# The SiLU of two gates cut into halves, the last head's transposes in another bank, and earlier row transposes

## The chip, the cores and the metric

One core of a Trainium2 chip. The metric is the device time of one execution, in microseconds (us). The core's engines run side by side, each through its own instruction stream, and meet at semaphores: TensorE (PE; its weight loads PEld), VectorE (DVE), ScalarE (ACT), GpSimd (POOL), and SyncE (SP), whose stream issues the DMAs. TensorE writes only to PSUM, which has eight banks of 128x512 fp32.

## The reference

A two-layer decoder trunk on 512 rows of 1024 columns in fp32. The change lies in layer 0 and at its end:

```python
proj = h @ w_in_even[i]
(qa, ka, va, ga, qi, ki, wi, qb, kb, vb, gb, lr) = _split(proj, EVEN_SPLIT)
...
o_a = dsa_attention(...)                                # 8 heads of 64, softmax over chosen keys
o_a = o_a.reshape(B, S, A_W) * jax.nn.silu(ga)
...
o_b = gla(...); o_b = o_b * lax.rsqrt(jnp.mean(o_b * o_b, axis=-1, keepdims=True) + EPS)
o_b = o_b.reshape(B, S, B_VW) * jax.nn.silu(gb)
x = x + jnp.concatenate([o_a, o_b], axis=-1) @ w_out_even[i]
```

Layer 1 (a gated causal convolution of width 31, LayerNorm, an output projection) and the last RMSNorm follow.

## The kernel before

Rows are handled in TB = 4 tiles of 128. A product with fp32 weights is three products of split operands: each weight tile `w_raw` is cut into `w_hi` (ScalarE, `split_hi`, L884) and `w_lo` (GpSimd, `split_lo`, L678, or in quarters, L687), and the activations into `hT_hi` and `hT_lo`. The weights come in "slots" of 1 MB, numbered in the order of use. Slots 12 and 13 (S_GB) make the gate of head group B, slots 14 and 15 (S_GA) the gate of group A, slots 16 to 22 (S_OE) the output projection of layer 0, whose product is made from seven combinations of quarters ("late b", "late a", "s1", ...; `mixed_unit`, L2209).

**Attention** runs as 32 steps, step n being row tile n // 8 and head n % 8. On TensorE the steps lie between the gate projections of slots 12 to 15: half a row tile of projection (six matmuls, L1886), the transposes of step n's probabilities (`prob_transpose`, L2103), and after every second step the products of the last two steps with the values (`pv`, L2116) and the logits of the next two (`qk_pair`, L2091). What a step passes through, in order:

- TensorE writes the logits of step n to bank 4 + n % 2; VectorE adds the bias and mask that GpSimd has made (L710), keeps the result in `r_g` and takes the row maximum (`logits`, L1439, semaphore `logit_ready`), then its negative (L1443, `max_ready`);
- ScalarE takes the exponential with the sum of each row (`soft`, L930 and its accumulator read; `prob_ready`);
- TensorE transposes it, in one to four blocks of 128, into bank 6 (L2103, `probT_done`); VectorE copies bank 6 to SBUF (L1462, `probT_ready`); the next step's transposes wait for that copy; `pv` accumulates a row tile's eight heads in bank 7, which VectorE empties once a row tile (`empty_oa`, L1451).

**The gates.** ScalarE empties the gate projection of each row tile from its bank into `gate_b` (which is `r_vb`, 128x2048) or `gate_a` (`r_qkb`, 128x2048), L895. ScalarE holds one table of functions at a time; the exponential and SiLU need different ones, and a switch is an instruction of its own, ACT_TABLE_LOAD. The SiLU of the whole `gate_b` is one instruction (L1029) behind the last row tile of slot 13, ahead of `split_hi` of slot 16 and of the exponential of step 18. The SiLU of row tiles 0 to 2 of `gate_a` is one instruction (L1031) after the last exponential; row tile 3 gets its SiLU while its bank is emptied. VectorE multiplies `gate_b` in at steps 20 to 23 (L1479) and `gate_a` at the end (L1490 for row tiles 0 to 2, L1495 for row tile 3).

**The hand-over to the output projection.** After the last `pv`, TensorE transposes the gated rows (`quad_transposes(chunk, tile, bank)`, L2163, eight transposes into two banks): group B's late and early row tiles into banks 0 to 3, then group A's early ones into banks 4 and 5, and later group A's late ones. The banks 0 to 3 have held the gate projections of slots 14 and 15: row tiles 1, 2 and 3 of group A's gate were in banks 0, 1 and 2. ScalarE takes the high halves of what was transposed (L1043, L1049) and a copy (L1045), VectorE the low halves (L1525, L1512), and `mixed_unit` begins with "late b", whose three passes of four matmuls (high by high, high by low weights, low by high) want these in turn.

## Time and profile before

| | us |
|---|---|
| median of three timed runs | 503.53 (502.63 to 504.79) |
| the profiled execution, its own time | 501.69 |
| its span, first to last instruction | 500.0 |
| granted TensorE clock, mean | 0.998 of full speed |

In the profiled execution TensorE is busy for 97% of the span, VectorE for 74%, GpSimd for 68% and ScalarE for 51%. Matmul ends in the trace are modelled and overlap the next start, so a busy TensorE is not TensorE at its peak. A row of a timeline gives start and duration in us, engine, line, operation, output<-inputs, shapes and count, and in brackets how long the engine stood idle before it and what ended the wait.

### The profile page before, as it was taken

The page shows a single profiled execution, that of the slowest core. Times are in us where ns is not written, and L with a number is a line of the kernel's source. Part 1 is how long each engine was busy: PE and PEld are TensorE (multiplying, and loading weights), DVE is VectorE, ACT ScalarE, POOL GpSimd, SP SyncE. Part 2 cuts the span into 40 slices and gives each one's busy share as a digit, 9 for nine tenths or more (in the row PEclk, how much of TensorE's full clock was granted, in tenths as well). Part 3 has the DMA queues.
Part 4 walks back from the last instruction along what each step waited for, and adds up shares of the span by engine and source line. Part 5 has one row for each costly group of instructions (what it writes and reads, how often), then busy time and mean ns, then how long its engine had stood idle before and what let it go on. Part 6 is the DMA issues. An engine that isn't in the chain of part 4 may idle for free.

```text
span 500.0 us, 8573 instructions
## 1 busy us (share of the span) xinstructions
PE 483.6 (97%) x3263; PEld 386.6 (77%) x3263; DVE 371.7 (74%) x770; ACT 253.0 (51%) x416; POOL 337.7 (68%) x207
## 2 busy tenths in 40 slices
PE   7999999999999999799999999999999999999994
PEld 6877888788888787677778879887777778778883
DVE  3797699676996547558596373999999999858814
ACT  6735744241241433724486546557666656448203
POOL 5370759769984286657439937869999999940601
PEclk9999999999999999999999999999999999999999
DMA  8347243376448122202281433608877672411004
GB/s 279 109 153 274 86 140 114 72 269 235 175 182 288 50 85 85 86 1 85 84 340 43 126 84 86 168 23 190 191 190 184 176 194 85 170 68 55 0 1 168
DMA packets 50807, 67.43 MB, mean 135 GB/s; under 512 B 4649, under 2 KB 32340, under 8 KB 49743
## 3 DMA queue, kind: packets, MB, share of 16 engines
q1 hardware_dynamic: 50766, 66.89, 43.2%
q8 instruction: 26, 0.43, 0.3%
q14 instruction: 15, 0.11, 0.1%
HBM read 58.77 MB, written 7.91 MB: 133 GB/s over the span
## 4 chain that ended last, share of the span: by engine, by line
PE 78%; POOL 8%; ACT 5%; issue 4%; DVE 4%; POOLq 0%; ACTq 0%
PE bank L1866 29%; PE bank L1886 24%; PE bank L2209 7%; POOL w_lo L678 4%; PE bank L2091 2%; PE bank L2258 2%; PE bank L2116 2%; PE bank L2028 1%; PE bank L2103 1%; PE bank L2271 1%; PE bank L1902 1%; POOL r_g L785 1%; PE bank L2047 1%; PE bank L1956 1%; PE bank L1797 1%
## 5 line engine op out<-in xcount | busy, mean ns | idle before, releaser
L678 POOL TENSOR_TENSOR w_lo<-w_raw,w_hi 128x2048 fp32r<-128x2048 f32 (+1 forms) x30 | 136.3, 4546 | 51.7 <-ACT w_hi L884 50.7
L1866 PE MATMUL bank<-hT_hi,w_hi 128*128 128x512 f32 (+1 forms) x280 | 110.5, 395 | 0.0
L1866 PE MATMUL bank<-hT_lo,w_hi 128*128 128x512 f32 (+1 forms) x280 | 110.4, 394 | 0.0
L1866 PE MATMUL bank<-hT_hi,w_lo 128*128 128x512 f32 (+1 forms) x280 | 109.8, 392 | 0.0
L1886 PE MATMUL bank<-w_hi,hT_hi 128*128 128x512 f32 x188 | 76.8, 408 | 0.0
L884 ACT ACTIVATE w_hi<-w_raw 128x2048 fp32r<-128x2048 f32 (+1 forms) x35 | 65.7, 1880 | 16.4 <-PE bank L1886 9.9
L1886 PE MATMUL bank<-w_hi,hT_lo 128*128 128x512 f32 x188 | 73.5, 391 | 0.0
L1886 PE MATMUL bank<-w_lo,hT_hi 128*128 128x512 f32 x188 | 73.4, 391 | 0.0
L1666 DVE SCALAR_TENSOR_TENSOR bank<-r_va,pvec,bank 128x512 f32<-128x512 f32 x94 | 69.1, 753 | 2.2
L1866 PEld LDWEIGHTS bank<-hT_lo,w_hi 128*128 128x128 f32 (+1 forms) x280 | 52.3, 187 | 15.4 <-issue 4.8
L1866 PEld LDWEIGHTS bank<-hT_hi,w_hi 128*128 128x128 f32 (+1 forms) x280 | 52.3, 187 | 12.7 <-issue 1.4
L1866 PEld LDWEIGHTS bank<-hT_hi,w_lo 128*128 128x128 f32 (+1 forms) x280 | 52.3, 187 | 11.8 <-issue 0.7
L785 POOL TENSOR_TENSOR r_g<-r_g 128x512 f32<-128x512 f32 x40 | 50.6, 1301 | 6.6 <-ACT r_g L1123 6.6
L710 POOL TENSOR_TENSOR r_g<-r_x,neg_mask 128x128 f32<-128x128 f32 (+3 forms) x32 | 26.5, 830 | 37.7 <-DVE row_max L1439 30.9
L930 ACT ACTIVATE r_g<-r_g,neg_max 128x128 f32<-128x128 f32 (+3 forms) x32 | 18.0, 561 | 50.4 <-DVE neg_max L1443 50.3
L1886 PEld LDWEIGHTS bank<-w_hi,hT_hi 128*128 128x128 f32 x188 | 35.3, 188 | 10.1 <-issue 2.4
L1886 PEld LDWEIGHTS bank<-w_hi,hT_lo 128*128 128x128 f32 x188 | 35.3, 188 | 7.7
L1886 PEld LDWEIGHTS bank<-w_lo,hT_hi 128*128 128x128 f32 x188 | 35.4, 188 | 6.2
L1666 DVE SCALAR_TENSOR_TENSOR bank<-r_qkb,pvec,bank 128x512 f32<-128x512 f32 x48 | 35.2, 753 | 1.0
L1462 DVE COPY r_g<-bank 128x128 f32<-128x128 f32 (+3 forms) x32 | 15.7, 490 | 26.2 <-PE bank L2116 14.5
L666 POOL TENSOR_TENSOR rstd<-stat,minus_half 128x1 f32<-128x1 f32 (+1 forms) x13 | 9.7, 747 | 33.7 <-DVE stat L1229 22.6
L687 POOL TENSOR_TENSOR w_lo<-w_raw,w_hi 128x512 fp32r<-128x512 f32 x20 | 27.2, 1370 | 0.9 <-ACT w_hi L884 0.9
(285 smaller groups left out, 882.0 us busy)
## 6 DMA issues: line engine op xcount, KB each, us to landing
w_raw<-in_w_in_even_dram SPq DMA_DIRECT2D x14, 1024.0 KB, 5.4
w_raw<-in_w_in_odd_dram SPq DMA_DIRECT2D x16, 512.0 KB, 5.3
r_x<-in_w_out_even_dram SPq DMA_DIRECT2D x5, 1024.0 KB, 7.6
t_kept<-r_x SPq DMA_DIRECT2D x4, 1024.0 KB, 5.1
w_raw<-in_w_in_odd_dram SPq DMA_DIRECT2D x4, 1024.0 KB, 8.0
w_raw<-in_w_out_odd_dram SPq DMA_DIRECT2D x4, 1024.0 KB, 5.1
r_att<-u_kept SPq DMA_DIRECT2D x12, 258.0 KB, 4.3
r_ka<-u_kept SPq DMA_DIRECT2D x12, 258.0 KB, 4.7
```

What stands on the lines that cost most here:

```text
L678: nc.gpsimd.tensor_tensor(v(w_lo[j % 3]), v(raw(j)), v(w_hi[j % 3]).bitcast(F32), ALU.subtract).then_inc(lo_ready, 1)
L687: ins = nc.gpsimd.tensor_tensor(w_lo[j % 3][:, cols], w_raw[j % 2][:, cols], w_hi[j % 3][:, cols].bitcast(F32), ALU.subtract)
L710: nc.gpsimd.tensor_tensor(masked[n % 2][:, 0:w], bias_cols(h, w), neg_mask[:, MASK_AT[tb]:MASK_AT[tb] + w], ALU.add).then_inc(masked_ready, 1)
L785: nc.gpsimd.tensor_tensor(acc[i % 2], acc[i % 2], prod[((POOL_TAPS - 2) * c + i) % 3], ALU.add).then_inc(pool_added, 1)
L884: nc.scalar.activation(v(w_hi[j % 3]), v(raw(j)), ACT.Copy).then_inc(hi_ready, 1)
L930: nc.scalar.activation(prob[n % 2][:, 0:w], logit[n % 2][:, 0:w], ACT.Exp, bias=neg_max[:, n:n + 1], accum_out=row_sum[:, n:n + 1]).then_i ...
L1462: nc.vector.tensor_copy(probT[n % 2][:, 0:w], bank[6][:, 0:w]).then_inc(probT_ready, 1)
L1666: ins = nc.vector.scalar_tensor_tensor(out=acc, in0=u, scalar=w, in1=acc, op0=ALU.mult, op1=ALU.add)
L1866: ins = nc.tensor.matmul(proj_bank(g)[0:m, :], w[:, k, P * i:P * i + m], h[:, k, :], start=(n == 0), stop=(n == 3 * KC - 1))
L1886: ins = nc.tensor.matmul(proj_bank(g)[:], h[:, k, P * t:P * t + P], w[:, i, :], start=(first and i == 0 and q == 0), stop=(final and i == ...
L2091: ins = nc.tensor.matmul(bank[4 + i][:, c0:c1], qaT[64 * i:64 * i + 64, h // 2, P * tb:P * tb + P], kaT[64 * i:64 * i + 64, h // 2, c0:c1] ...
L2209: ins = nc.tensor.matmul(b[:], lo if q == 2 else hi, (wl if q == 1 else wh)[:, i, :], start=(n < 3 and q == 0 and i == 0), stop=(q == 2 an ...
```

## The change

Four edits. (1) The SiLU of `gate_b` is two instructions of 128x1024: one between the exponentials of steps 18 and 19, one between those of steps 20 and 21. `split_hi` of slot 16 thereby comes right after the emptying of slot 13. (2) The SiLU of row tiles 0 to 2 of `gate_a` is one of row tiles 0 and 1 and, behind the emptying of row tile 3, one of row tile 2; VectorE's product is cut in the same way, with `empty_oa(3)` between its parts. (3) Step 31's transposes go into bank 4, last used by the logits of step 30, and wait for `logit_ready` of that step and not for the copy of step 30. (4) The first eight row transposes (banks 0 and 1) wait for the emptying of row tile 2 of group A's gate; only the next eight (banks 2 and 3) wait for row tile 3.

```diff
+        PT_BANK = lambda n: 4 if n == NSTEP - 1 else 6
...
-                        for n in (n0 + 2, n0 + 3):
-                            if n < NSTEP:
-                                soft(n)
+                        if n0 + 2 < NSTEP:
+                            soft(n0 + 2)
+                        if s_ == S_GA and u < 2:
+                            act.wait_ge(act_emptied, evacs_through(FIRST[S_GB] + 2 * u + 1, "act"))
+                            half = gate_b[:, 2 * u:2 * u + 2, :]
+                            nc.scalar.activation(half, half, ACT.Silu).then_inc(gates_silu, 1)
+                        if n0 + 3 < NSTEP:
+                            soft(n0 + 3)
...
-                    if s_ == S_GB + 1:
-                        act.wait_ge(act_emptied, evacs_through(FIRST[S_GB] + 3, "act"))
-                        nc.scalar.activation(r_vb[:], r_vb[:], ACT.Silu).then_inc(gates_silu, 1)
             act.wait_ge(act_emptied, evacs_through(FIRST[S_GA] + 2, "act"))
-            nc.scalar.activation(gate_a[:, 0:TB - 1, :], gate_a[:, 0:TB - 1, :], ACT.Silu).then_inc(gates_silu, 1)
+            nc.scalar.activation(gate_a[:, 0:2, :], gate_a[:, 0:2, :], ACT.Silu).then_inc(gates_silu, 1)
             empty(FIRST[S_GA] + TB - 1, gate_a[:, TB - 1, :], func=ACT.Silu)
+            nc.scalar.activation(gate_a[:, 2, :], gate_a[:, 2, :], ACT.Silu).then_inc(gates_silu, 1)
...
-                nc.vector.tensor_copy(probT[n % 2][:, 0:w], bank[6][:, 0:w]).then_inc(probT_ready, 1)
+                nc.vector.tensor_copy(probT[n % 2][:, 0:w], bank[PT_BANK(n)][:, 0:w]).then_inc(probT_ready, 1)
...
-                    dve.wait_ge(gates_silu, 1)
+                    dve.wait_ge(gates_silu, t // 2 + 1)
...
-            dve.wait_ge(gates_silu, 2)
+            dve.wait_ge(gates_silu, 3)
             dve.wait_ge(oa_emptied, TB - 1)
-            nc.vector.tensor_tensor(oa[:, 0:TB - 1, :], oa[:, 0:TB - 1, :], gate_a[:, 0:TB - 1, :],
-                                    ALU.mult).then_inc(mixed_a, 1)
+            nc.vector.tensor_tensor(oa[:, 0:2, :], oa[:, 0:2, :], gate_a[:, 0:2, :], ALU.mult).then_inc(mixed_a, 1)
             empty_oa(TB - 1)
+            dve.wait_ge(gates_silu, 4)
+            nc.vector.tensor_tensor(oa[:, 2, :], oa[:, 2, :], gate_a[:, 2, :], ALU.mult).then_inc(mixed_a, 1)
...
                 pe.wait_ge(prob_ready, n + 1)
-                if n >= 1:
+                if n == NSTEP - 1:
+                    pe.wait_ge(logit_ready, n)
+                elif n >= 1:
                     pe.wait_ge(probT_ready, n)
...
-            pe.wait_ge(act_emptied, evacs_through(FIRST[S_GA] + TB - 1, "act"))
+            pe.wait_ge(act_emptied, evacs_through(FIRST[S_GA] + 2, "act"))
             pe.wait_ge(mixed_b, TB)
             quad_transposes(4, 2, 0)
+            pe.wait_ge(act_emptied, evacs_through(FIRST[S_GA] + TB - 1, "act"))
             quad_transposes(4, 0, 2)
             pe.wait_ge(mixed_a, 1)
             quad_transposes(0, 0, 4)
...
-                        pe.wait_ge(mixed_a, 2)
+                        pe.wait_ge(mixed_a, 3)
```

ScalarE's order from the emptying of slot 13 to the exponentials of row tile 2 (steps 16 to 23, 128x384 each), in the kernel before:

```order
81 L895 ACTIVATE r_vb<-bank 128x512 [waits group_done]
82 L1029 ACT_TABLE_LOAD
83 L1029 ACTIVATE r_vb<-r_vb 128x2048 [waits act_emptied]
84 L884 ACTIVATE w_hi<-w_raw 128x2048 [waits group_done,raw_in0]
85 L930 ACT_TABLE_LOAD [waits probT_done]
86 L930 ACTIVATE r_g,row_sum<-r_g,neg_max 128x384 [waits max_ready]
87 L930 ACTIVATE r_g,row_sum<-r_g,neg_max 128x384 [waits probT_done,max_ready] x5
```

and in the changed kernel, where its lines stand one lower (L885 is `split_hi`, L931 the exponential, L1024 the SiLU):

```order
82 L885 ACTIVATE w_hi<-w_raw 128x2048 [waits group_done,raw_in0]
83 L931 ACTIVATE r_g,row_sum<-r_g,neg_max 128x384 [waits probT_done,max_ready]
84 L1024 ACT_TABLE_LOAD
85 L1024 ACTIVATE r_vb<-r_vb 128x1024 [waits act_emptied]
86 L931 ACT_TABLE_LOAD [waits probT_done]
87 L931 ACTIVATE r_g,row_sum<-r_g,neg_max 128x384 [waits max_ready]
88 L931 ACTIVATE r_g,row_sum<-r_g,neg_max 128x384 [waits probT_done,max_ready]
89 L1024 ACT_TABLE_LOAD
90 L1024 ACTIVATE r_vb<-r_vb 128x1024 [waits act_emptied]
91 L931 ACT_TABLE_LOAD [waits probT_done]
92 L931 ACTIVATE r_g,row_sum<-r_g,neg_max 128x384 [waits max_ready]
```

One switch there and back around 2048 columns has become two around 1024 each, and the weight split has moved ahead of the first exponential.

TensorE's order from step 31's transposes to the output projection, before:

```order
1014 L2103 MATMUL bank<-ident,r_g 128x128 [waits probT_ready,prob_ready]
1015 L2103 MATMUL bank<-ident,r_g 128x128 x3
1016 L2116 MATMUL bank<-r_va,r_g 64x64 [waits probT_ready]
1017 L2116 MATMUL bank<-r_va,r_g 64x64 x7
1018 L2116 MATMUL bank<-r_va,r_g 64x64 [waits probT_ready]
1019 L2116 MATMUL bank<-r_va,r_g 64x64 x7
1020 L2163 MATMUL bank<-ident,r_ob 128x128 [waits mixed_b,act_emptied]
1021 L2163 MATMUL bank<-ident,r_ob 128x128 x15
1022 L2163 MATMUL bank<-ident,r_oa 128x128 [waits mixed_a]
```

and in the changed kernel (L2110 is the transpose of step 31, L2123 `pv`, L2170 the row transposes):

```order
1014 L2110 MATMUL bank<-ident,r_g 128x128 [waits logit_ready,prob_ready]
1015 L2110 MATMUL bank<-ident,r_g 128x128 x3
1016 L2123 MATMUL bank<-r_va,r_g 64x64 [waits probT_ready]
1017 L2123 MATMUL bank<-r_va,r_g 64x64 x7
1018 L2123 MATMUL bank<-r_va,r_g 64x64 [waits probT_ready]
1019 L2123 MATMUL bank<-r_va,r_g 64x64 x7
1020 L2170 MATMUL bank<-ident,r_ob 128x128 [waits mixed_b,act_emptied]
1021 L2170 MATMUL bank<-ident,r_ob 128x128 x7
1022 L2170 MATMUL bank<-ident,r_ob 128x128 [waits act_emptied]
1023 L2170 MATMUL bank<-ident,r_ob 128x128 x7
1024 L2170 MATMUL bank<-ident,r_oa 128x128 [waits mixed_a]
```

No instruction of TensorE has moved; the first wait names another semaphore, and the sixteen row transposes have a second wait in their middle.

## Rows read from the trace of the kernel before

**Rows 1.** The page: the chain that ended last, share of the span by engine.

```profile
PE 78%; POOL 8%; ACT 5%; issue 4%; DVE 4%; POOLq 0%; ACTq 0%
```

**Rows 2.** Waits from 200 to 256 us: who for whom, sum, times, longest.

```profile
PE bank L2103 <- ACT r_g L930: 2.9, 1, 2.9
```

**Rows 3.** Timeline of ScalarE, 205 to 213 us.

```profile
205.67 1.28 ACT L1029 ACT_TABLE_LOAD   x1
206.97 1.91 ACT L1029 ACTIVATE r_vb<-r_vb 128x2048 f32<-128x2048 f32 x1
208.78 1.90 ACT L884 ACTIVATE w_hi<-w_raw 128x2048 fp32r<-128x2048 f32 x1
210.70 1.28 ACT L930 ACT_TABLE_LOAD   x1
212.00 0.61 ACT L930 ACTIVATE r_g<-r_g,neg_max 128x384 f32<-128x384 f32 x1
```

**Rows 4.** Timeline of TensorE: transposes of steps 18, 19 and 21, and before.

```profile
209.43 0.40 PE L1886 MATMUL bank<-w_hi,hT_lo 128*128 128x512 f32 x1
212.76 0.55 PE L2103 MATMUL bank<-ident,r_g 128*128 128x128 f32 x3 [2.93 <-ACT r_g L930]
...
216.43 0.49 PE L2103 MATMUL bank<-ident,r_g 128*128 128x128 f32 x3
...
221.79 0.49 PE L2103 MATMUL bank<-ident,r_g 128*128 128x128 f32 x3
```

**Rows 5.** Timeline of VectorE: step 20's row maximum handed over.

```profile
215.63 0.15 DVE L1443 TENSOR_SCALAR neg_max<-row_max 128x1 f32<-128x1 f32 x1
```

**Rows 6.** Timeline of ScalarE at 60 us: a table load whose activation waited.

```profile
60.48 1.28 ACT L974 ACT_TABLE_LOAD   x1
63.55 1.06 ACT L974 ACTIVATE r_oa<-r_ob 128x1024 f32<-128x1024 f32 x1 [1.79 <-DVE r_ob L1316]
```

**Rows 7.** Timeline of TensorE from step 31's transposes to the output projection.

```profile
249.06 0.63 PE L2103 MATMUL bank<-ident,r_g 128*128 128x128 f32 x4 [0.49 <-DVE r_g L1462]
...
250.47 0.69 PE L2116 MATMUL bank<-r_va,r_g 128*64 128x64 f32 x16 [0.17 <-DVE r_g L1462]
251.84 1.97 PE L2163 MATMUL bank<-ident,r_ob 128*128 128x128 f32 x16 [0.68 <-ACT r_qkb L895]
...
254.59 1.16 PE L2209 MATMUL bank<-w_hi,hT_hi 128*128 128x512 f32 x4
...
256.50 1.08 PE L2209 MATMUL bank<-w_hi,hT_lo 128*128 128x512 f32 x4
```

**Rows 8.** Timeline of ScalarE, 248 to 255 us.

```profile
248.53 1.28 ACT L1031 ACT_TABLE_LOAD   x1
249.82 1.48 ACT L1031 ACTIVATE r_qkb<-r_qkb 128x1536 f32<-128x1536 f32 x1
251.21 0.58 ACT L895 ACTIVATE r_qkb<-bank 128x512 f32<-128x512 f32 x1
...
253.75 0.69 ACT L1043 ACTIVATE hT_hi<-bank,pb 128x512 fp32r<-128x512 f32 x1
```

**Rows 9.** Timeline of VectorE, 251 to 256 us.

```profile
251.34 1.76 DVE L1490 TENSOR_TENSOR r_oa<-r_oa,r_qkb 128x1536 f32<-128x1536 f32 x1 [0.92 <-ACT r_qkb L1031]
...
253.97 0.69 DVE L1495 TENSOR_TENSOR r_oa<-r_oa,r_qkb 128x512 f32<-128x512 f32 x1
254.58 1.29 DVE L1525 TENSOR_TENSOR hT_lo<-r_vb,hT_hi 128x512 fp32r<-128x512 f32 x2
```

**Rows 10.** Timeline of GpSimd: `w_lo` of slot 19.

```profile
267.22 4.64 POOL L678 TENSOR_TENSOR w_lo<-w_raw,w_hi 128x2048 fp32r<-128x2048 f32 x1
```

**Rows 11.** Timeline of TensorE: the pass that uses slot 19's `w_lo` first.

```profile
272.84 1.09 PE L2209 MATMUL bank<-w_lo,r_g_split 128*128 128x512 f32 x4
```

**Rows 12.** SyncE's timeline: issue of the loads of slots 16 and 17.

```profile
187.34 19.52 SPq L529 DMA_DIRECT2D w_raw<-in_w_out_even_dram  x2
```

**Rows 13.** DMA issues, 170 to 300 us: count, KB each, median us to landing.

```profile
w_raw<-in_w_out_even_dram SPq DMA_DIRECT2D x2, 1024.0 KB, 5.1
```

More of the change, by code:

```diff
@@ L2099, in prob_transpose @@
                 pe.wait_ge(prob_ready, n + 1)
-                if n >= 1:
+                if n == NSTEP - 1:
+                    pe.wait_ge(logit_ready, n)
+                elif n >= 1:
                     pe.wait_ge(probT_ready, n)
                 for i in range(tb + 1):
-                    ins = nc.tensor.transpose(bank[6][:, P * i:P * i + P], prob[n % 2][:, P * i:P * i + P], ident[:])
+                    ins = nc.tensor.transpose(bank[PT_BANK(n)][:, P * i:P * i + P], prob[n % 2][:, P * i:P * i + P], ident[:])
                 ins.then_inc(probT_done, 1)
```

## The prediction

> **What bounds the kernel now.** The first view to read is the chain of work that ended last: TensorE has 78% of it [rows 1]. So a cut pays where TensorE itself stands still, or where the work that TensorE hands on comes earlier. The second view is the list of waits in the attention stage, restricted to 200 to 256 us, with TensorE as the engine that waits: one wait of 2.9 us for the exponential [rows 2] is nearly all that TensorE loses inside the stage. The third is the timeline of that place. ScalarE loads the SiLU table at 205.67, runs the SiLU of 2048 columns, splits a weight slot, loads the exponential's table again and starts step 18's exponential only at 212.00 [rows 3]; TensorE, whose last projection matmul started at 209.43, starts step 18's transposes at 212.76 [rows 4]. The fourth is the timeline of the end of the stage, where TensorE stands three times, for 0.49, 0.17 and 0.68 us [rows 7].
>
> **Part 1, the SiLU of gate B in halves.** What goes: TensorE's matmuls follow each other at 0.23 us, so step 18's transposes could have started at 209.66. They started at 212.76: 3.10 us.
>
> What comes instead, on ScalarE, step by step. `split_hi` of slot 16 starts at 205.67, where the table load stood. Its data must be there: the first of the two loads was issued at 187.34 [rows 12] and such a load lands after 5.1 us [rows 13], some 13 us early; and the buffer that it writes is free, since slot 13's last matmuls are what ScalarE has just emptied. It takes 1.92 us up to the next instruction [rows 3], so step 18's exponential starts at 207.59 (its table is still loaded) and hands over, with the accumulator read, 0.71 us later at 208.30: 1.36 us before TensorE asks. First half: table load 208.32, SiLU from 209.62. The trace has no SiLU of 1024 columns; an exponential of 1024 columns took 1.06 us [rows 6], and the SiLU's own rows (1.48 for 1536, 1.91 for 2048 [rows 3, 8]) fall on the same line, 1.06 by 0.43 us per 512 columns. Table load back at 210.70, step 19's exponential at 212.00, handed over at 212.71. TensorE would come to step 19's transposes 3.10 us earlier than at 216.43 [rows 4], at 213.33: 0.62 us to spare. Step 20's maximum is handed over at 215.78 less 3.10 [rows 5], 212.68, so its exponential runs from 212.73, not delayed, to 213.54 (with accumulator read about 213.45). Second half: load 213.5, SiLU 214.8, load 215.9, exponential of step 21 from 217.1 to a hand-over at 217.9. TensorE comes to it at 221.79 less 3.10 [rows 4], 218.69: 0.8 us to spare. From step 22 on, ScalarE is where it was, 3.10 us earlier. The two more table loads (2 x 1.28 us) and the cut SiLU cost nothing as long as these two margins hold; both are made of the time that ScalarE otherwise spends waiting for maxima. VectorE's product with gate B's third row tile comes at step 22, well after the second half. Term of part 1: 3.10 us, with 3.10 as its upper end and 1.9 as its lower, if each half took 1 us more than these rows: step 19 would then be late by 0.4 and step 21 by a further 0.8.
>
> **Rule against it.** The rows show a switch of table as 1.30 us from the start of the load to the start of the activation, with 0.02 us of idle on either side (205.67 to 206.97 and 210.70 to 212.00 [rows 3], 248.53 to 249.82 [rows 8]). The Trainium skill, page "ScalarE: Activation LUTs", section "What ACT_TABLE_LOAD costs", puts a drain of about 1.38 us beside the load, 2.66 us for every switch, and its rules say to finish with one set before switching. By the page's figure the two halves would overrun both margins; no drain is visible at any of this trace's switches.
>
> **Parts 2 to 4, the end of the stage** (times of the kernel before; part 1 is taken off at the end). Step 31's transposes no longer wait for step 30's copy: they start at 248.57, 0.49 us sooner. `pv` of step 31 started 1.41 us after those transposes and then waited for the copy of step 31, which follows them, so it moves by the same 0.5 and more, to about 249.9, and ends at 250.6 with its 0.69 us [rows 7]. The row transposes waited until 251.84 for row tile 3's emptying [rows 7, 8]; the first eight now need only row tile 2, emptied before the table load of 248.53 [rows 8]. They run from 250.6, at 0.9 us for eight (half of 16), to 251.5. ScalarE meanwhile: the SiLU of two row tiles starts at 249.82 as before and takes 0.97 up to the next instruction where 1536 columns took 1.39 [rows 8]; the emptying of row tile 3 runs from 250.8 to 251.4, so the second eight are not held; the SiLU of row tile 2 (0.5 us) follows, then at 251.85 the first L1043, where it started at 252.59 before. The second L1043 starts 1.16 us after the first, at 253.0 against 253.75 [rows 8]. VectorE: 1024 columns of product lie between 0.69 for 512 and 1.76 for 1536 [rows 9], 1.2 by the line through both; 250.9 to 252.1. TensorE wants it at 252.4, so the third eight run to 253.3. The first matmul of "late b" needs the second L1043, which is now the later of the two: it starts 0.84 us after that one's start before (254.59 against 253.75), so at 253.75 to 253.85: 0.75 to 0.85 us sooner. I take 0.8.
>
> Does it last? VectorE now has an emptying and one product more behind each other: 252.1, then 0.95 for `empty_oa`, then two products of 512 columns, 0.6 each back to back, end near 254.3 against 254.66 before, so its low halves come only 0.35 us sooner, ending at 255.5 where they ended at 255.87 [rows 9]. The third pass of "late b" wants them at 256.50 less 0.8 [rows 7], 255.7: 0.2 us to spare. If that failed, the term would fall from 0.8 to 0.4. Next is GpSimd: its `w_lo` of slot 19 ended at 271.86 [rows 10] for a pass at 272.84 [rows 11], 0.98 us to spare; GpSimd starts this run of work behind ScalarE, 0.75 us sooner, so it keeps 0.9. Everything later in the chain (the layer's last sums, the convolution) starts from TensorE's results, and no piece of the chain is a DMA. Bounds of this term: 0.3 (only the copy's and the emptying's wait partly gone) and 1.3 (0.49 + 0.17 + 0.68, all three waits of [rows 7] and nothing late behind them).
>
> **Sum.** 3.10 + 0.8 = 3.9 us. The profiled execution took 501.69, so 497.8; the median of the timed runs is 1.84 us above that execution, 503.53, and less 3.9 it is 499.6. A measurement of this kernel can tell about 0.5%, 2.5 us, from no change.
>
> **Rivals.**
> - *The tail gives nothing* (VectorE's lengthened sequence holds "late b", or ScalarE's): only part 1 stays, 3.1 us, 500.4. For it: 0.2 us to spare. Against: even then 0.4 stays.
> - *The exponentials of steps 19 and 21 come late by a little.* For it: margins of 0.62 and 0.8 us. If each half ran y over, TensorE would stand for y - 0.62 at step 19 and 2y - 0.8 in all (both halves delay step 21): 1.2 us for y = 1, 1.5 for y = 1.15, which gives 501.1. Against: every duration used is a row.
> - *The gain is absorbed* by something that does not move with TensorE: 503.5. For it: nothing in these rows; the loads of slots 16 and 17 are early, and the later ones are triggered by work that moves too.
> - *Slower: a switch costs more when it falls between two exponentials.* Place: the four loads of the two halves. Let each cost x more. Step 19 is then late by 2x - 0.62, step 21 by a further 2x - 0.2, together 4x - 0.8; it eats the 3.9 from x = 1.2 us on. The widest such distance in a row is 60.48 to 63.55 [rows 6], 3.07 us, 1.77 over 1.30: that would be 6.3 us of standing, 2.4 us slower, 505.9; but that activation waited for VectorE, and the three other switches have x = 0. With the drain of the Trainium skill's page "ScalarE: Activation LUTs", x = 1.38 and the kernel would come out 0.8 us slower, at 504.3.
>
> **How the numbers follow.** The forecast, 499.6, has 0.62, and by the ends of its terms and the scatter of the runs (2.2 us over three) reaches from 498.4 to 500.9; the tail without gain 0.15; late exponentials 0.10; absorbed 0.07; slower 0.03; more than forecast, up to 498.2, 0.03. The range 498.2 to 501.9 takes in all but the last two losing cases and some scatter. Faster by over 0.5% means under 501.0: the forecast, the tail rival, the larger gain and a part of the late exponentials, less what the scatter takes, 0.80 (0.62 + 0.15 + 0.03 is already that, and the part and the scatter cancel); within 0.5%: 0.16; slower: 0.04.
>
> **What would show it.** Part 1 is right if the wait of step 18's transposes for the exponential is gone, two pairs of table loads stand some 5 us apart, and neither of the next transposes shows an idle time over 0.1 us; wrong if one is held for the exponential. Part 2 to 4 is right if the 0.49 and 0.68 us are gone, the first matmul of "late b" comes about 5.5 us after step 31's transposes start less 0.3, near 5.2, and its third pass has no idle time before it; wrong if VectorE's L1525 ends last there. The step to doubt first is the pair of margins in part 1.

## The result, and the profile after

| | before | changed kernel |
|---|---|---|
| median of the timed runs | 503.5 us (502.63 to 504.79, 4 runs) | 498.02 us (497.88 to 498.11, 4 runs) |
| profiled execution, its own time | 501.69 | 498.11 |
| its span | 500.0 | 496.4 |
| ratio of the medians | | 0.9889 (0.9867 to 0.9910) |

The change gains 5.5 us; 3.9 were forecast, and 498.02 lies 0.2 us below the low end of the range. For the profiled execution the forecast was 497.8, and it took 498.11. So the sum over the trace holds, and 1.6 us of the gain is to be looked for between the profiled execution and the median.

The page of the changed kernel, the chain that ended last by engine, answers to [rows 1]:

```profile
PE 78%; POOL 9%; ACT 4%; issue 3%; DVE 3%; DMA 1%; SPq 0%; POOLq 0%; ACTq 0%
```

TensorE's share of the chain has stayed. ScalarE's timeline, 205 to 219 us, answers to [rows 3] (start, duration, engine, line, operation, output<-inputs, shapes, count, in brackets the idle time before and its releaser). L885 is the weight split, L931 the exponential, L1024 the SiLU of gate B:

```profile
205.94 1.90 ACT L885 ACTIVATE w_hi<-w_raw 128x2048 fp32r<-128x2048 f32 x1
207.75 0.61 ACT L931 ACTIVATE r_g<-r_g,neg_max 128x384 f32<-128x384 f32 x1
...
208.46 1.28 ACT L1024 ACT_TABLE_LOAD   x1
209.76 1.06 ACT L1024 ACTIVATE r_vb<-r_vb 128x1024 f32<-128x1024 f32 x1
210.83 1.28 ACT L931 ACT_TABLE_LOAD   x1
212.13 0.62 ACT L931 ACTIVATE r_g<-r_g,neg_max 128x384 f32<-128x384 f32 x1
212.65 0.19 ACT L931 ACTIVATION_READ_ACCUMULATOR r_g<-r_g,neg_max 128x1 f32 x1
...
213.79 1.28 ACT L1024 ACT_TABLE_LOAD   x1
215.09 1.06 ACT L1024 ACTIVATE r_vb<-r_vb 128x1024 f32<-128x1024 f32 x1
216.16 1.28 ACT L931 ACT_TABLE_LOAD   x1
217.46 0.62 ACT L931 ACTIVATE r_g<-r_g,neg_max 128x384 f32<-128x384 f32 x1
217.98 0.19 ACT L931 ACTIVATION_READ_ACCUMULATOR r_g<-r_g,neg_max 128x1 f32 x1
```

Step 18's exponential starts at 207.75 where it started at 212.00. The two halves lie each in a pair of table loads. TensorE's timeline answers to [rows 4]: the transposes of steps 18, 19 and 21.

```profile
210.05 0.49 PE L2110 MATMUL bank<-ident,r_g 128*128 128x128 f32 x3
...
213.67 0.49 PE L2110 MATMUL bank<-ident,r_g 128*128 128x128 f32 x3
...
219.01 0.49 PE L2110 MATMUL bank<-ident,r_g 128*128 128x128 f32 x3
```

No row has a bracket: the 2.93 us are gone, and neither half holds TensorE. TensorE at the end of the stage answers to [rows 7]:

```profile
245.72 0.66 PE L2110 MATMUL bank<-ident,r_g 128*128 128x128 f32 x4
...
247.16 0.69 PE L2123 MATMUL bank<-r_va,r_g 128*64 128x64 f32 x16 [0.17 <-DVE r_g L1466]
247.77 1.97 PE L2170 MATMUL bank<-ident,r_ob 128*128 128x128 f32 x16
249.58 1.04 PE L2170 MATMUL bank<-ident,r_oa 128*128 128x128 f32 x8
250.97 1.17 PE L2216 MATMUL bank<-w_hi,hT_hi 128*128 128x512 f32 x4 [0.36 <-ACT hT_hi L1047]
...
252.90 1.08 PE L2216 MATMUL bank<-w_hi,hT_lo 128*128 128x512 f32 x4
```

The waits of 0.49 and 0.68 us are gone, 0.17 has stayed, and one of 0.36 us has come: "late b" (250.97) now waits for ScalarE's high halves (L1047). ScalarE's L1047 and VectorE's low halves there, which answer to [rows 8, 9]:

```profile
250.13 0.70 ACT L1047 ACTIVATE hT_hi<-bank,pb 128x512 fp32r<-128x512 f32 x1
```

```profile
251.30 1.28 DVE L1530 TENSOR_TENSOR hT_lo<-r_vb,hT_hi 128x512 fp32r<-128x512 f32 x2
```

**Where the 3.6 us between the two profiled executions are.** The changed kernel's execution happens to run later by 0.39 us when step 16's transposes start (204.54 before, 204.93 after, ahead of all that was changed). Step 19's transposes start at 213.67 instead of 216.43: 2.76 us sooner, and with that 0.39 it is 3.15 us for part 1. From step 19's transposes to "late b" it was 38.16 us (216.43 to 254.59) and is 37.30 (213.67 to 250.97): 0.86 us for parts 2 to 4. Together 4.0, less 0.39, is 3.6 us, and the spans differ by 3.6 (500.0 less 496.4). The 0.39 us is no effect of the change as far as the runs show: the same distance between two executions of the kernel before is 0.33 us (step 18's transposes at 212.76 in one, 213.09 in the other, further down).

### The profile page after: what moved, and what is told of

Its sections match the earlier page's. It is cut to its first block, busy times and chain, and to the rows that moved or that the text cites. A ratio compares the mean times of both kernels' runs of the same rounds, so it can differ in the third digit from the quotient of the medians.

```text
span 496.4 us, 8578 instructions
## 1 busy us (share of the span) xinstructions
PE 482.7 (97%) x3263; PEld 386.3 (78%) x3263; DVE 371.8 (75%) x771; ACT 255.6 (51%) x420; POOL 338.2 (68%) x207
## 4 chain that ended last, share of the span: by engine, by line
PE 78%; POOL 9%; ACT 4%; issue 3%; DVE 3%; DMA 1%; SPq 0%; POOLq 0%; ACTq 0%
PE bank L1871 29%; PE bank L1891 25%; PE bank L2216 7%; POOL w_lo L679 4%; PE bank L2096 2%; PE bank L2266 2%; PE bank L2123 2%; PE bank L2110 2%; PE bank L2033 2%; PE bank L2279 1%; PE bank L1907 1%; DMA w_raw<-in_w_in_even_dram 1%; POOL r_g L786 1%; POOL w_lo L742 1%; PE bank L2052 1%
## 5 line engine op out<-in xcount | busy, mean ns | idle before, releaser
L885 ACT ACTIVATE w_hi<-w_raw 128x2048 fp32r<-128x2048 f32 (+1 forms) x35 | 65.7, 1880 | 16.0 <-PE bank L1891 9.9
L931 ACT ACTIVATE r_g<-r_g,neg_max 128x128 f32<-128x128 f32 (+3 forms) x32 | 18.0, 562 | 44.4 <-DVE neg_max L1447 44.4
```

The lines of the kernel that those rows point to most:

```text
L885: nc.scalar.activation(v(w_hi[j % 3]), v(raw(j)), ACT.Copy).then_inc(hi_ready, 1)
L931: nc.scalar.activation(prob[n % 2][:, 0:w], logit[n % 2][:, 0:w], ACT.Exp, bias=neg_max[:, n:n + 1], accum_out=row_sum[:, n:n + 1]).then_i ...
```

## The experiments

In what follows "the kernel before" and "the changed kernel" are the two kernels of the diff. Each group of runs on one chip had its own executions of the kernel before beside it; their median was 503.45, 503.41 and 503.44 us in the three groups. The changed kernel itself was run again only in the first group (the experiments up to "The whole change, beside these"). Where a later variant is set against its 498.02 and 498.13, the two stand on different chips, so differences of 0.1 to 0.5 us between those medians are weak evidence by themselves; the distances inside the traces carry the readings there.

### The kernel before, run again

No edit.

> The kernel before, unchanged. Its profiled execution took 501.69 us and its timed ones 502.63 to 504.79, while the changed kernel's profiled and timed ones agree within 0.3 us (497.88 to 498.11). Theory A (the extra 1.8 us belongs to the kernel before: something in it waits for longer in some executions): its runs here again scatter by 1 us and more, with a median near 503.5, and the kernels run beside it scatter less the more of the change they have. Theory B (the extra came with the chip or the hour of those runs): here its runs agree within 0.5 us and lie near 501.7 to 502.

Measured: 503.49 us (501.91 to 504.61, 12 executions); beside it 23 more, 503.45 (501.8 to 505.2). Each execution has a mean granted clock of TensorE, and the times fall into groups by it:

| mean granted clock | executions of 35 | us |
|---|---|---|
| 0.998 | 8 | 501.80 to 502.68, middle 502.1 |
| 0.992 to 0.995 | 23 | 503.29 to 503.99, middle 503.5 |
| 0.989 to 0.990 | 4 | 504.61 to 505.20 |

On the two other chips the kernel before had 0 of 11 and 4 of 11 executions at 0.998. The execution profiled before the prediction (501.69, clock 0.998) is of the first group, 0.4 us below its middle; the median lies in the second. This time the profiled execution was one of the second: 503.48 us, clock 0.995. Where its clock is lost stands in the view of stretches of time (stretch, its length, TensorE's busy time and rows, granted clock, DMA share, GB/s):

```profile
211.00:214.00 3.00, 0.91 (x11) 0.93 0.03 12
214.00:216.00 2.00, 2.00 (x28) 0.50 0.00 0
216.00:218.00 2.00, 2.00 (x11) 0.75 0.00 0
```

and two of these stretches in the earlier profiled execution of the same kernel (501.69 us):

```profile
211.00:214.00 3.00, 1.24 (x27) 1.00 0.00 0
214.00:216.00 2.00, 2.00 (x19) 1.00 0.00 0
```

From about half a microsecond after TensorE has resumed, the clock is 0.50 of full speed, 1.2 GHz instead of 2.4. TensorE's timeline of the slower execution shows what that costs:

```profile
213.09 0.55 PE L2103 MATMUL bank<-ident,r_g 128*128 128x128 f32 x3 [2.93 <-ACT r_g L930]
213.57 1.55 PE L2116 MATMUL bank<-r_va,r_g 128*64 128x64 f32 x24
215.05 1.65 PE L2091 MATMUL bank<-r_ka,r_qa 64*128 64x192 f32 x8
216.63 0.65 PE L1886 MATMUL bank<-w_hi,hT_hi 128*128 128x512 f32 x1
```

`pv` took 1.55 and `qk_pair` 1.65 us; in the earlier profile both took 0.92 us. From step 18's transposes to step 19's it is 5.19 us here (213.09 to 218.28) and was 3.67 there [rows 4]: 1.5 us lost. The groups of the table differ by 1.4 us (503.5 less 502.1). So the 1.84 us that the prediction carried over as a constant is for its greater part, 1.4, the price of the same wait, paid in the clock behind it; the other 0.4 is the distance of the profiled execution from the middle of its group. What the third group has was not profiled.

The mean clock has a second part. In every profile the clock also falls behind TensorE's last matmul, when nothing is left for TensorE to do and the fall costs nothing. It is in the views of the kernel before (501.69 us; last matmul over at 493.39) and of the last variant below (498.16 us; over at 489.84):

```profile
498.00:500.00 2.00, 0.00 (x0) 0.54 0.56 211
```

```profile
492.00:494.00 2.00, 0.00 (x0) 0.50 0.62 230
```

The first fell 4.8 us after the last matmul (at about 498.16, from a clock of 0.58 over 498 to 499), the second 2.2 us after it (at about 492.02, from 0.51 over 492 to 493). Over a span of 500 us that moves the mean by some 0.002 to 0.004 without moving the time, and it is why executions without any costly fall have anything from 0.995 to 0.999.

### Part 1 alone

```diff
-                        for n in (n0 + 2, n0 + 3):
...
+                        if s_ == S_GA and u < 2:
+                            act.wait_ge(act_emptied, evacs_through(FIRST[S_GB] + 2 * u + 1, "act"))
+                            half = gate_b[:, 2 * u:2 * u + 2, :]
+                            nc.scalar.activation(half, half, ACT.Silu).then_inc(gates_silu, 1)
...
-                    dve.wait_ge(gates_silu, 1)
+                    dve.wait_ge(gates_silu, t // 2 + 1)
```

> Only part 1: gate B's SiLU in two halves between the exponentials of steps 18 and 19 and of 20 and 21, the slot's split ahead of them; the end of the attention stage as before. Both theories: TensorE's wait of 2.9 us is gone and the profiled span falls by 3.1 to 3.2 us. Under B the time falls by 3.1 us as well (ratio 0.9938); under A by more than that, up to 4.9 us (0.990), if what varies is the wait for that SiLU.

Measured: 498.94 us (498.80 to 499.65, 6 executions), ratio 0.9913 (0.9887 to 0.9940); all six at a clock of 0.996 to 0.998. That is 4.5 us: the 3.1 of the trace and 1.4 of the clock. Two of the waits of [rows 7] are there as they were:

```profile
246.44 0.63 PE L2105 MATMUL bank<-ident,r_g 128*128 128x128 f32 x4 [0.49 <-DVE r_g L1464]
...
249.22 1.97 PE L2165 MATMUL bank<-ident,r_ob 128*128 128x128 f32 x16 [0.68 <-ACT r_qkb L895]
```

### Parts 2 to 4 alone

```diff
+        PT_BANK = lambda n: 4 if n == NSTEP - 1 else 6
...
-            nc.scalar.activation(gate_a[:, 0:TB - 1, :], gate_a[:, 0:TB - 1, :], ACT.Silu).then_inc(gates_silu, 1)
+            nc.scalar.activation(gate_a[:, 0:2, :], gate_a[:, 0:2, :], ACT.Silu).then_inc(gates_silu, 1)
...
-            pe.wait_ge(act_emptied, evacs_through(FIRST[S_GA] + TB - 1, "act"))
+            pe.wait_ge(act_emptied, evacs_through(FIRST[S_GA] + 2, "act"))
```

> Only the parts at the end of the attention stage: step 31's transposes in bank 4, gate A's SiLU and product in two pieces, the first eight row transposes waiting for row tile 2 only; gate B's SiLU whole as before. Both theories: 0.8 us (0.83 by the trace of the changed kernel) from step 31's transposes to late b. Under B the time falls by 0.8 us (0.9984); under A, if what varies lies in the end of the stage, by up to 2.6 us (0.995).

Measured: 503.21 us (502.58 to 504.03, 12 executions), ratio 1.0000 (0.9984 to 1.0015): as a median, nothing clear of noise, though the interval just reaches the 0.8 us. Yet its trace shows the 0.86 us: from step 19's transposes (218.45) to "late b" (255.75) it is 37.30 us, against 38.16 in the kernel before. The clock tells why the median hides it. The profiled one (502.86) shows the same fall at the same place, 0.50 over 214 to 216 us, and by their clocks (0.990 to 0.995) and times all twelve have it. Six of them took 502.58 to 502.98 and one 503.44, where the kernel before with one fall has 503.29 to 503.99, middle 503.5; five at 0.990 took 503.80 to 504.03, where the kernel before has 504.61 to 505.20. Like with like, some 0.7 to 1.1 us. That none of the twelve kept the clock, where 8 of 35 did, may be chance (at 8 of 35 for each it would come about in 4 cases of 100) and stays open.

### The whole change, beside these

> The changed kernel again, beside the same runs of the kernel before. Theory B: 3.9 to 4.0 us less than the kernel before (0.9921), as the sum of e2_halves and e3_end. Theory A: 5.4 us less (0.989).

Measured: 498.13 us (497.89 to 498.54, 6 executions), ratio 0.9897 (0.9873 to 0.9921); clock 0.996 to 0.998. Against part 1 alone, on the same chip and with an undisturbed clock on both sides, it is 0.8 us less (498.94 to 498.13), and that is the term of parts 2 to 4. The wait itself and the fall behind it are two things that part 1 takes away at once; the next two runs take them apart.

### The wait filled, the order as before

The kernel before; TensorE does 46 matmuls of the bf16 identity into bank 6 while it waits for step 18's exponential. What they write is overwritten by the transposes.

```diff
-                pe.wait_ge(prob_ready, n + 1)
                 if n >= 1:
                     pe.wait_ge(probT_ready, n)
+                if n == 18:
+                    keep_clock(46, bank[6])
+                pe.wait_ge(prob_ready, n + 1)
```

> The kernel before, with 46 matmuls of 128 columns of the identity by itself into bank 6, whose result is overwritten, issued while TensorE waits for step 18's exponential. The wait's length is not changed. New theory (clock): the 1.8 us by which most executions of the kernel before lie above its fastest are TensorE's clock, which after the idle 2.9 us is granted at 0.50 for some 3.4 us. Then this kernel loses nothing of that: the fastest and the median fall together at 501.8 to 502.2 us, and the granted clock after the wait is 1.00 in every slice. Rival (the extra lies elsewhere, in the loads or at the start): the median stays near 503.5 with 1 us and more of scatter.

Measured: 502.16 us (501.97 to 502.34, 7 executions), ratio 0.9971 (0.9960 to 0.9983). All seven have a clock of 0.996 to 0.999; of the 11 executions of the kernel before beside them none had over 0.995, and they took 503.27 to 505.03. The exponential is as late as it was, and so are the transposes:

```profile
209.98 2.74 PE L1797 MATMUL bank<-ident_bf 128*128 128x128 bf16 x46
213.08 0.55 PE L2105 MATMUL bank<-ident,r_g 128*128 128x128 f32 x3 [0.35 <-ACT r_g L930]
213.55 0.92 PE L2118 MATMUL bank<-r_va,r_g 128*64 128x64 f32 x24
```

They start at 213.08, as in the slower execution above (213.09), but `pv` takes 0.92 us again instead of 1.55, and the stretch behind has the full clock:

```profile
214.00:216.00 2.00, 2.00 (x28) 1.00 0.03 8
```

Apart from these matmuls only the order of the two waits was changed, and the exponential's still ends last. So 1.25 us (503.41 less 502.16) is what the idleness cost beyond its own length in the median.

The Trainium skill, page "TensorE: Matmul & The Clock Gate", section "Part 1: The HAM clock gate", has the engine's clock fall to half after idleness; the rows of both executions agree with the half speed, and show the fall behind 2.93 us of idleness in one execution and not in another.

### The wait shortened

The kernel before; only slot 16's weight split goes behind step 18's exponential. The SiLU stays in one piece ahead of it.

```diff
-                if s_ != 2:
+                if s_ not in (2, S_GA):
                     split_hi(s_ + 2)
...
                                 soft(n)
+                            if n == 18:
+                                split_hi(S_GA + 2)
```

> The kernel before, with slot 16's weight split moved behind step 18's exponential and nothing else: SiLU whole, two table loads. TensorE's wait shrinks by the split's 1.9 us, from 3.1 to 1.2. Clock theory: 1.9 us from the wait and nothing left of the clock's loss if 1.2 us of idle time do not make it fall: median 499.9 to 500.1, 3.4 to 3.6 less than the kernel before. If the clock still falls: 501.6. Rival without the clock: 1.9 less than whatever the kernel before shows, 501.6, with the same scatter.

Measured: 500.29 us (500.10 to 500.58, 5 executions), ratio 0.9933 (0.9921 to 0.9946), clock 0.996 to 0.998 in all.

```profile
211.44 0.55 PE L2105 MATMUL bank<-ident,r_g 128*128 128x128 f32 x3 [1.14 <-ACT r_g L930]
```

A wait of 1.14 us is left. No fall follows it in the profiled execution, nor in the other four by their clocks and times. The median lies 0.2 us above what the clock theory gave, and 1.3 below what either rival gave. The gain, 3.1 us, is the 1.8 by which the wait is shorter (2.93 less 1.14) and 1.3, the rest, for the clock. An instruction of 1.9 us put on the other side of an exponential is worth 3.1.

### Order or halves

The changed kernel with gate B's SiLU in one piece between the exponentials of steps 18 and 19: the order of the change without its halving.

```diff
-                        if s_ == S_GA and u < 2:
-                            act.wait_ge(act_emptied, evacs_through(FIRST[S_GB] + 2 * u + 1, "act"))
-                            half = gate_b[:, 2 * u:2 * u + 2, :]
-                            nc.scalar.activation(half, half, ACT.Silu).then_inc(gates_silu, 1)
+                        if s_ == S_GA and u < 1:
+                            act.wait_ge(act_emptied, evacs_through(FIRST[S_GB] + 3, "act"))
+                            nc.scalar.activation(r_vb[:], r_vb[:], ACT.Silu).then_inc(gates_silu, 2)
```

> The changed kernel with gate B's SiLU in one piece of 128x2048 between the exponentials of steps 18 and 19 (two table loads in place of four). By the rows this episode is 0.85 us longer than the first half was, and step 19's exponential had 0.63 us to spare (handed over 212.84, transposes at 213.67), so TensorE waits about 0.05 to 0.2 us at step 19: 0.1 to 0.3 us slower than the changed kernel, 498.2 to 498.4. If the two halves are what brings the gain, it is slower by 1 us and more.

Measured: 498.24 us (498.04 to 498.28, 4 executions), ratio 0.9891 (0.9878 to 0.9905); the changed kernel had 498.02 and 498.13. ScalarE and TensorE at step 19:

```profile
209.51 1.91 ACT L1023 ACTIVATE r_vb<-r_vb 128x2048 f32<-128x2048 f32 x1
...
212.73 0.62 ACT L931 ACTIVATE r_g<-r_g,neg_max 128x384 f32<-128x384 f32 x1
213.25 0.19 ACT L931 ACTIVATION_READ_ACCUMULATOR r_g<-r_g,neg_max 128x1 f32 x1
```

```profile
213.19 0.40 PE L1890 MATMUL bank<-w_hi,hT_lo 128*128 128x512 f32 x1
213.49 0.55 PE L2109 MATMUL bank<-ident,r_g 128*128 128x128 f32 x3
```

Step 19's exponential is handed over at 213.44, and the transposes start at 213.49, 0.30 us after the matmul ahead of them, where these follow each other at 0.23: 0.07 us late. The halves buy no more than that 0.1 us; what pays is that the exponential and the split come before the SiLU.

### Row tile 2 of gate A straight from its bank

The changed kernel; row tile 2 of group A's gate gets its SiLU while its bank is emptied, behind the table load, as row tile 3 does. This saves ScalarE one instruction of 128x512 ahead of "late b".

```diff
-                        if s_ == S_GA + 1 and u < TB - 1:
+                        if s_ == S_GA + 1 and u < TB - 2:
...
+            empty(FIRST[S_GA] + 2, gate_a[:, 2, :], func=ACT.Silu)
...
-            nc.scalar.activation(gate_a[:, 2, :], gate_a[:, 2, :], ACT.Silu).then_inc(gates_silu, 1)
```

> The changed kernel with row tile 2 of gate A emptied with SiLU straight from its bank behind the table load, and so without the SiLU of row tile 2 by itself: one ACT instruction of 512 columns less on the way to L1047, whose second instance held late b by 0.36 us in the changed kernel. Expected: that idle time gone, 0.35 to 0.5 us less than the changed kernel, 497.6. If VectorE's low halves hold the third pass of late b instead, 0.1 to 0.2 us less only.

Measured: 497.84 us (497.60 to 498.10, 4 executions), ratio 0.9885 (0.9871 to 0.9898). TensorE, the first and third pass of "late b", and VectorE's low halves:

```profile
250.33 1.15 PE L2216 MATMUL bank<-w_hi,hT_hi 128*128 128x512 f32 x4
...
252.46 1.19 PE L2216 MATMUL bank<-w_hi,hT_lo 128*128 128x512 f32 x4
```

```profile
251.12 1.29 DVE L1530 TENSOR_TENSOR hT_lo<-r_vb,hT_hi 128x512 fp32r<-128x512 f32 x2
```

The wait of 0.36 us is gone: "late b" starts 0.95 us after the row transposes ahead of it (249.38), where it took 1.39 in the changed kernel. But the third pass now starts 2.13 us after the first, where it took 1.93: VectorE's low halves, whose sequence has not become shorter, take 0.2 us back. 0.24 us net in the trace, 0.2 to 0.3 in the medians, which small sets on different chips don't tell clearly from nothing: less than the 0.35 to 0.5 expected, and by the mechanism named there as the other case. It is the lowest median of all kernels run.

### Step 31's transposes in bank 6 again

```diff
-        PT_BANK = lambda n: 4 if n == NSTEP - 1 else 6
+        PT_BANK = lambda n: 6
```

and the wait for the copy of step 30 (`probT_ready`) restored; the rest as in the changed kernel.

> The changed kernel with step 31's transposes back in bank 6, behind the copy of step 30. The gain of this part alone was put at 0.49 us on TensorE's way. But in the changed kernel late b was held by ScalarE for 0.36 us, and ScalarE's way to it starts with the last exponential and not with these transposes. Expected if that wait hides it: 0.1 to 0.2 us slower than the changed kernel (0.49 less 0.36), 498.2; if the parts simply add: 0.5 us slower, 498.5.

Measured: 498.21 us (497.95 to 498.27, 5 executions), ratio 0.9901 (0.9879 to 0.9922).

```profile
246.21 0.63 PE L2108 MATMUL bank<-ident,r_g 128*128 128x128 f32 x4 [0.49 <-DVE r_g L1466]
...
250.98 1.17 PE L2214 MATMUL bank<-w_hi,hT_hi 128*128 128x512 f32 x4
```

The 0.49 us are back and the 0.36 ahead of "late b" are gone. From step 30's transposes to "late b" it is 6.94 us (244.04 to 250.98), in the changed kernel 6.86 (244.11 to 250.97). So the other bank, by itself, brings 0.1 us: TensorE arrives sooner and waits for ScalarE.

### One wait ahead of all sixteen row transposes

```diff
-            pe.wait_ge(act_emptied, evacs_through(FIRST[S_GA] + 2, "act"))
+            pe.wait_ge(act_emptied, evacs_through(FIRST[S_GA] + TB - 1, "act"))
             pe.wait_ge(mixed_b, TB)
             quad_transposes(4, 2, 0)
-            pe.wait_ge(act_emptied, evacs_through(FIRST[S_GA] + TB - 1, "act"))
```

> The changed kernel with the one wait for row tile 3's emptying ahead of all sixteen row transposes of group B. That emptying ends 0.86 us after the last pv could hand over (247.72 against 248.58 in the changed kernel's trace): the row transposes start 0.8 us later, and after their 2.7 us late b is held by them and not by ScalarE's 0.36 us: about 0.5 us slower than the changed kernel, 498.5. If ScalarE's way is the bound anyway: same.

Measured: 498.61 us (498.45 to 498.85, 5 executions), ratio 0.9910 (0.9888 to 0.9932).

```profile
248.51 1.97 PE L2170 MATMUL bank<-ident,r_ob 128*128 128x128 f32 x16 [0.79 <-ACT r_qkb L896]
...
251.26 0.93 PE L2216 MATMUL bank<-w_hi,hT_hi 128*128 128x512 f32 x3
```

From step 30's transposes (243.99) to "late b" 7.27 us, 0.41 over the changed kernel: the second wait is worth 0.4 us in the trace, 0.5 to 0.6 in the medians. Of the 0.79 us that it saves, half is taken by ScalarE's high halves.

### Gate A's SiLU and product in one piece

```diff
-            nc.scalar.activation(gate_a[:, 0:2, :], gate_a[:, 0:2, :], ACT.Silu).then_inc(gates_silu, 1)
+            nc.scalar.activation(gate_a[:, 0:3, :], gate_a[:, 0:3, :], ACT.Silu).then_inc(gates_silu, 1)
...
-            nc.vector.tensor_tensor(oa[:, 0:2, :], oa[:, 0:2, :], gate_a[:, 0:2, :], ALU.mult).then_inc(mixed_a, 1)
+            nc.vector.tensor_tensor(oa[:, 0:3, :], oa[:, 0:3, :], gate_a[:, 0:3, :], ALU.mult).then_inc(mixed_a, 2)
```

> The changed kernel with gate A's SiLU and VectorE's product of row tiles 0 to 2 each in one piece again. ScalarE's way to L1047 gets shorter by the fixed part of an instruction (0.1 us), VectorE's product starts 0.42 us later and takes 1.76 us in place of 1.23: the third eight row transposes are held by it until about 250.2, 0.6 us later, and VectorE's low halves come 0.2 us later. Expected: 0.2 to 0.3 us slower than the changed kernel, 498.3; if the pieces bring nothing: same within 0.1.

Measured: 498.40 us (498.18 to 498.60, 6 executions), ratio 0.9906 (0.9884 to 0.9928).

```profile
248.86 1.09 PE L2167 MATMUL bank<-ident,r_ob 128*128 128x128 f32 x8 [0.19 <-ACT r_qkb L896]
250.23 1.09 PE L2167 MATMUL bank<-ident,r_oa 128*128 128x128 f32 x8 [0.28 <-DVE r_oa L1493]
251.08 1.17 PE L2213 MATMUL bank<-w_hi,hT_hi 128*128 128x512 f32 x4
```

The later emptying holds the second eight row transposes for 0.19 us, the longer product the third eight for 0.28; from step 30's transposes (243.91) to "late b" it is 7.17 us, so cutting the gate is worth 0.3.

### Both variants together

The changed kernel with gate B's SiLU in one piece and row tile 2 of gate A from its bank.

> The changed kernel with gate B's SiLU in one piece between the exponentials of steps 18 and 19, and row tile 2 of gate A emptied with SiLU straight from its bank. Each alone gave 498.24 and 497.84 (the changed kernel 498.02 and 498.13). Expected 497.7 to 497.9: the simpler kernel with the end's gain kept.

Measured: 498.00 us (497.79 to 498.16, 5 executions), ratio 0.9897 (0.9875 to 0.9919), 0.1 above what was expected, and no better than the bank variant alone. One table switch and back fewer bring ScalarE nothing that anybody waits for.

## Why the prediction was wrong, and where it was right

**The step that failed is the last of the sum: 503.53 less 3.9.** The prediction set the 1.84 us between the median and the profiled execution as a part of the time that stays. It was not: some 1.4 us of it was TensorE at 1.2 GHz behind the 2.93 us wait, by their clocks in 27 of 35 executions of the kernel before, but not in the profiled one. The changed kernel has no such wait, and none of its 10 timed executions has a clock (0.996 to 0.998) or a time that speaks of a fall. The gain of the median is thus the 4.0 of the traces and 1.25 (the filled wait) to 1.5 (the slower trace) for the clock, 5.3 to 5.5 us; 5.5 was measured first and 5.3 when both kernels were run again (503.45 less 498.13). The filled wait shows it by itself (1.25 us with the exponential as late as before), the shortened wait again. The hint was in the numbers shown ahead of the prediction: a profiled execution below all three timed runs, at a clock of 0.998, and timed runs spread over 2.2 us. The prediction read that spread as scatter, and put only 0.03 on a gain greater than its forecast's own 498.4 to 500.9. With the fall priced as a case, the median's forecast would have been near 498.1.

**Part 1, 3.10 us:** right, 3.15 in the trace. Step 19's exponential was handed over by 212.84 (212.65 and 0.19) and its transposes came at 213.67, 0.83 us to spare where 0.62 was worked out; step 21's by 218.17 for transposes at 219.01, 0.84 where it was 0.8. The SiLU of 1024 columns took 1.06 us, as taken from the exponential of that size. The worry over the halves had no object: even the SiLU in one piece, in the new place, is late by only 0.07 us.

**The rule against it.** Each of the four new table loads is followed by its activation 1.30 us after its start, 0.02 after its end (208.46 to 209.76, 210.83 to 212.13, 213.79 to 215.09, 216.16 to 217.46). x is 0 in the prediction's term, and the losing case of 505.9 or 504.3 is excluded. The Trainium skill's page "ScalarE: Activation LUTs", section "What ACT_TABLE_LOAD costs", puts a drain of about 1.38 us beside each load; no row here shows one, and where an activation came later than 1.30 us after its load's start, as at 60.48 [rows 6], it waited for another engine or a DMA.

**Parts 2 to 4, 0.8 us:** right, 0.86 in the trace and 0.8 between part 1 alone and the whole. From step 31's transposes to "late b" 5.2 us were forecast, 5.25 was measured. The order of causes was right too: ScalarE's second L1047 ends last, VectorE's low halves were done at 252.58 for a pass at 252.90, 0.3 us to spare where 0.2 was worked out. What the prediction did not say is how unevenly its three edits share it: the second wait 0.4, the cut of gate A 0.3, the other bank 0.1, each as the distance in the trace that comes back when it alone is taken out.

**GpSimd** kept its distance: `w_lo` of slot 19 ended at 268.24 (263.61 and 4.63) for a pass at 269.24, 1.0 us.

```profile
263.61 4.63 POOL L679 TENSOR_TENSOR w_lo<-w_raw,w_hi 128x2048 fp32r<-128x2048 f32 x1
```

**The rivals.** "The tail gives nothing" is refuted by 498.94 against 498.13, "late exponentials" by the margins, "absorbed" by the 5.3 us between the two kernels run side by side. For parts 2 to 4 alone, a change of 0.8 us did vanish in the median, but into the mixture of clocks and not into a wait.

**Open:** what the executions at 0.989 to 0.990 have besides (they are 1.1 to 1.7 us longer than the middle of those with one fall, and none was profiled). A second fall of the same size would fit, as an estimate: one fall of 3.4 us at half speed takes 0.0034 off the mean over 500 us, and they lie 0.002 to 0.006 below the others. Open too is why the same idleness of 2.93 us is followed by the fall in most executions and not in all.

## What to carry to other kernels

Before a gain is taken off a median, ask what lies between the profiled execution and that median: when the timed runs spread by more than the profile can explain, sort them by their mean granted clock, and look for a wait of the critical engine with a lower granted clock behind it. Then confirm the place in a profile, since the mean also counts the clock behind TensorE's last matmul, which costs nothing. Such a wait costs more than its length (here a stand of 3.1 us cost 4.5), and shortening it to 1.14 us was enough to be rid of the surplus. And what stands between an engine and the one that waits for it is a matter of order first: moving 1.9 us of work that nobody waits for behind a short exponential brought 3.1 of the 5.5 us with no other edit, while cutting the instructions brought 0.1 at one place and 0.3 at the other.

## What the runs showed of the hardware that was not expected

- The granted clock of TensorE fell to 0.50 behind 2.93 us of idleness, and not at once: it was at full speed when TensorE resumed (213.09), fell about half a microsecond later, and was back before 218. The surplus is 1.4 to 1.5 us, seen in two profiled executions with this wait and missing in a third; by their clocks 27 of 35 executions of the kernel before had it on one chip, 11 of 11 and 7 of 11 on two others. It did not come behind 1.14 us (none of 5), nor with the idleness filled by small matmuls (none of 7).
- The time from the start of idleness to the fall is not fixed: behind the last matmul it was 4.8 us in one profile and 2.2 us in another. That fits a wait of 2.93 us that is followed by the fall in some executions and not in others; no run here shows what decides it.
- Within one kernel the mean granted clock, 0.998 against 0.992 to 0.995, told the executions 1.4 us apart. Across kernels it does not by itself: one execution of the variant with row tile 2 from its bank has 0.995 at 497.91 us, 0.07 above its median, since the idle end of the run counts in the mean as well.
- On the page it is nearly invisible. The row of the granted clock of the slower execution of the kernel before, in tenths over 40 slices of 12.5 us, differs from that of the faster one, which is 9 throughout, in one digit: the slice from 213 to 226 us reads 8.

```profile
PEclk9999999999999999989999999999999999999999
```
